# An eight-core decoder trunk: branch C's shift-free products moved to the opening, before the modulation's shift is known

## The edit

The program opens with branch C of unit (0, 0). Both x tiles are normalised into the space of x's second half (xh), and hT first gets xh * gsP without the shift, five of eight blocks on VectorE (H_DVE) and three on ScalarE. For that only the scale is needed, so modulation tiles 2 and 3 come first, through slots like all others. TensorE multiplies T_CX with this shift-free hT, and T_CG too; in between it makes modulation tiles 0 and 1. VectorE evicts p_cg raw. The shift's part of the gate is 32 one-column products (p_bc), added as the bias of the silu. Then hT is made again with the shift, and V starts, each of its blocks followed by one pooled product. Sixteen 512-column products of the ones tile, read by nobody (WARM), stand behind the two scale products. 1/rms of the two tiles is Ln and Exp on ScalarE. The carry of the pooled sums into the second half is corrected there by 32 more one-column products (p_bx, in an ordinary bank). Modulation tile 5 of layer 0 moves from behind C to the merge (M2).

The queues: x's second tile comes as two loads, kc 0 to 3 and 4 to 7; the small parameters (cols) are issued behind x's first tile; POOL issues its first four tiles when that first x tile has landed, not both; mask, identity, bias and states are issued once T_V has landed. pooled(), pooled_product() and the helpers hold the same operations as before where not shown.

```diff
+H_DVE = 5
+WARM = 16
...
-        at = {"A": (0, 4), "C": (0, 5), "M6": (1, 0), "M10": (1, 1)}
+        at = {"A": (0, 4), "M2": (0, 5), "M6": (1, 0), "M10": (1, 1)}
...
+        ada(0, 2)
+        ada(0, 3)
+        warm = self.rings["bank"][RINGS["bank"] - 1]
+        for _ in range(WARM):
+            e.matmul(warm[:, :].rearrange("p (a b) -> p a b", a=4), self.ones[:, :], self.ones[:, :].unsqueeze(1).broadcast_to([128, 4, 128]), start=True, stop=True)
+        for g in range(4):
+            w = slot("m", 0, 0, T_CX)
+            e.wait_ge(*landed("m", 0, 0, T_CX))
+            for ti, (c0, n, n_p) in enumerate(TILES[0]):
+                if g == 0:
+                    e.wait_ge(*at("hp_dve", ti, H_DVE - 1))
+                    e.wait_ge(*at("hp_act", ti, KC - 1))
+                bk = bank("p_cx", 0, 0, g, ti)
+                project(bk[:, 0:n], lambda kc: w[:, (kc * 4 + g) * 128:(kc * 4 + g + 1) * 128], c0, n).then_inc(S["p_cx"], 1)
+        ada(0, 0)
+        w = slot("m", 0, 0, T_CG)
+        e.wait_ge(*landed("m", 0, 0, T_CG))
+        for ti, (c0, n, n_p) in enumerate(TILES[0]):
+            for g in range(4):
+                if ti and g == 2:
+                    bk = bank("p_bc", ring="side")
+                    e.wait_ge(*at("hf_dve", 0, 0))
+                    for c in range(4):
+                        for kc in range(KC):
+                            ins = e.matmul(bk[:, c:c + 1], w[:, (c * 8 + kc) * 128:(c * 8 + kc + 1) * 128], self.shb[:, kc:kc + 1], start=kc == 0, stop=kc == KC - 1)
+                    ins.then_inc(S["p_bc"], 1)
+                bk = bank("p_cg", 0, 0, g, ti)
+                project(bk[:, 0:n], lambda kc: w[:, (g * 8 + kc) * 128:(g * 8 + kc + 1) * 128], c0, n).then_inc(S["p_cg"], 1)
+            if ti == 0:
+                ada(0, 1)
...
+                    if (l, h) == (0, 0):
+                        if blk == 0:
+                            e.wait_ge(S["pw_in"], 16)
+                        pooled_product((0, 0, blk % 4, blk // 4), 512)
...
+                if (l, h) == (0, 1):
+                    w = slot("m", l, h, T_CX)
+                    bk = bank("p_bx")
+                    e.wait_ge(*landed("m", l, h, T_CX))
+                    for c in range(4):
+                        for kc in range(KC):
+                            ins = e.matmul(bk[:, c:c + 1], w[:, (kc * 4 + c) * 128:(kc * 4 + c + 1) * 128], self.shb[:, kc:kc + 1], start=kc == 0, stop=kc == KC - 1)
+                    ins.then_inc(S["p_bx"], 1)
...
+        for ti, (c0, n, n_p) in enumerate(TILES[0]):
             for kc in range(KC):
                 square(0, 0, ti, kc)
-        for t in (2, 3):
-            e.wait_ge(S["wq_in%d" % t], 16)
-            e.activation(out=self.wq[t - 2][:, 0:2048].rearrange("p (a b) -> p a b", a=2), in_=self.xT[:, 4 * t - 8:4 * t - 6, HALF:SEQ], func=AF.Copy).then_inc(S["wqa"], 1)
-        e.wait_ge(*at("mod", 0, 1))
+            e.wait_ge(*at("p_sq", 0, 0, ti, KC - 1))
+            e.activation(out=self.nwb[:, 0:n], in_=got("side", "p_ms", 0, 0, ti)[:, 0:n], func=AF.Ln, bias=self.epsc[:, 0:1], scale=1.0 / D).then_inc(S["ln_first"], 1)
+            e.wait_ge(*at("ln_first", ti))
+            e.activation(out=self.rstd[:, c0:c0 + n], in_=self.nwb[:, 0:n], func=AF.Exp, scale=-0.5).then_inc(S["rstd_first"], 1)
+            e.wait_ge(*at("rstd_first", ti))
         e.wait_ge(S["d_mod"], 1)
-        for kc in range(4, KC):
-            e.wait_ge(*at("hx", 0, 0, 0, kc))
-            e.activation(out=self.hT[:, kc, 0:512], in_=got("tmp", "hx", 0, 0, 0, kc)[:, :], func=AF.Identity,
-                         bias=self.modT[:, 0, kc, 0:1], scale=self.gsP[:, kc:kc + 1]).then_inc(S["h"], 1)
-        for kc in range(KC):
-            shifted(0, 0, 1, kc)
+        for ti, (c0, n, n_p) in enumerate(TILES[0]):
+            for kc in range(H_DVE, KC):
+                e.wait_ge(*at("xh", ti, kc))
+                e.activation(out=self.hT[:, kc, c0:c0 + n], in_=self.xT[:, kc, HALF + c0:HALF + c0 + n], func=AF.Identity,
+                             bias=0.0, scale=self.gsP[:, kc:kc + 1]).then_inc(S["hp_act"], 1)
+        for g in range(4):
...
+        first_h(0)
+        e.wait_ge(*at("bc"))
+        for g in range(4):
+            first_gate(0, g)
+        first_gate(1, 0)
+        first_gate(1, 1)
+        first_h(1)
+        first_gate(1, 2)
+        first_gate(1, 3)
...
+                        t = tile("tmp", "yc_b", *k)
+                        e.wait_ge(*at("p_yc", *k))
+                        e.activation(out=t[:, :], in_=got("bank", "p_yc", *k)[:, :], func=AF.Identity,
+                                     bias=self.pbs[:, blk % 4:blk % 4 + 1], scale=self.col(O_PS + blk % 4)).then_inc(S["yc_b"], 1)
...
+        for ti, (c0, n, n_p) in enumerate(TILES[0]):
+            e.wait_ge(*at("rstd_first", ti))
+            for kc in range(KC):
+                e.tensor_tensor(out=self.xT[:, kc, HALF + c0:HALF + c0 + n], in0=self.xT[:, kc, c0:c0 + n], in1=self.rstd[:, c0:c0 + n], op=ALU.mult).then_inc(S["xh"], 1)
+            modulation(0, 2 + ti)
+        for ti, (c0, n, n_p) in enumerate(TILES[0]):
+            for kc in range(H_DVE):
+                e.wait_ge(*at("xh", ti, kc))
+                e.tensor_scalar(out=self.hT[:, kc, c0:c0 + n], in0=self.xT[:, kc, HALF + c0:HALF + c0 + n], scalar1=self.gsP[:, kc:kc + 1], scalar2=None,
+                                op0=ALU.mult).then_inc(S["hp_dve"], 1)
+        for g in range(4):
+            pooled(0, 0, g)
+
+        def raw_gate(ti, g):
+            c0, n, n_p = TILES[0][ti]
+            e.wait_ge(*at("p_cg", 0, 0, g, ti))
+            e.tensor_copy(out=self.rawg[:, g, c0:c0 + n], in_=got("bank", "p_cg", 0, 0, g, ti)[:, 0:n]).then_inc(S["cg_raw"], 1)
+
+        def first_h(ti):
+            c0, n, n_p = TILES[0][ti]
+            e.wait_ge(*at("p_cg", 0, 0, 3, ti))
+            for kc in range(H_DVE):
+                e.tensor_scalar(out=self.hT[:, kc, c0:c0 + n], in0=self.xT[:, kc, HALF + c0:HALF + c0 + n], scalar1=self.gsP[:, kc:kc + 1],
+                                scalar2=self.modT[:, 0, kc, 0:1], op0=ALU.mult, op1=ALU.add).then_inc(S["hf_dve"], 1)
+
         modulation(0, 0)
+        for g in range(4):
+            raw_gate(0, g)
         modulation(0, 1)
-        for t in (2, 3):
-            e.wait_ge(S["wq_in%d" % t], 16)
-            e.tensor_copy(out=self.wq[t - 2][:, 2048:4096].rearrange("p (a b) -> p a b", a=2), in_=self.xT[:, 4 * t - 6:4 * t - 4, HALF:SEQ]).then_inc(S["wqd"], 1)
-            modulation(0, t)
-        for kc in range(4):
-            e.wait_ge(*at("hx", 0, 0, 0, kc))
-            e.tensor_scalar(out=self.hT[:, kc, 0:512], in0=got("tmp", "hx", 0, 0, 0, kc)[:, :], scalar1=self.gsP[:, kc:kc + 1], scalar2=self.modT[:, 0, kc, 0:1],
-                            op0=ALU.mult, op1=ALU.add).then_inc(S["h"], 1)
-        for kc in range(KC):
-            scaled(0, 0, 1, kc)
+        e.wait_ge(*at("mod", 0, 1))
+        step(e.tensor_copy(out=self.shb[:, :], in_=self.modT[:, 0, 0:8, 0]), "d_mod")
+        first_h(0)
+        raw_gate(1, 0)
+        raw_gate(1, 1)
+        e.wait_ge(*at("p_bc"))
+        e.tensor_copy(out=self.bc[:, :], in_=got("side", "p_bc")[:, 0:4]).then_inc(S["bc"], 1)
+        raw_gate(1, 2)
+        raw_gate(1, 3)
+        first_h(1)
...
+                    if (l, h) == (0, 0):
+                        for blk, rows, c0 in batch:
+                            k = (0, 0, blk % 4, blk // 4)
+                            c0 = blk // 4 * 512
+                            e.wait_ge(*at("c_si", *k))
+                            e.wait_ge(*at("yc_b", *k))
+                            e.tensor_tensor(out=self.yb[1][:, blk % 4, c0:c0 + 512], in0=got("tmp", "yc_b", *k)[:, :], in1=self.rawg[:, blk % 4, c0:c0 + 512],
+                                            op=ALU.mult).then_inc(S["yc"], 1)
...
-            if k == ("a", 0, 0):
-                e.wait_ge(S["x_in1"], 16)
-            if k == ("m", 0, 0, T_V):
-                e.wait_ge(S["wq_in3"], 16)
+            if k == ("a", 0, 2):
+                e.wait_ge(S["x_in0"], 16)
             src = d["wa"][k[1], k[2], :, :] if k[0] == "a" else d["wm"][k[1], k[3], :, :]
             e.dma_start(out=self.slots[f % NSLOT][:, :], in_=src).then_inc(self.w_in[f % NSLOT], 16)
             if k == ("m", 0, 0, T_A):
                 e.dma_start(out=self.wsT[:, :, :], in_=d["sguw"][0, :, :, :]).then_inc(S["ws_in"], 16)
-            if k == ("m", 0, 0, T_A + 2):
+            if k == ("m", 0, 0, T_V):
...
+        e.dma_start(out=self.xT[:, :, 0:512], in_=xp[:, :, 0:512]).then_inc(S["x_in0"], 16)
         e.dma_start(out=self.colsT[:, :], in_=d["cols"][:, :]).then_inc(S["cols_in"], 16)
-        for ti in range(2):
-            e.dma_start(out=self.xT[:, :, 512 * ti:512 * ti + 512], in_=xp[:, :, 512 * ti:512 * ti + 512]).then_inc(S["x_in%d" % ti], 16)
-        for t in (2, 3):
```

(39 more changed lines are left out.)

211 lines of the change are left out of this document (133 added, 78 removed).

## The computation

```python
mod = silu(c) @ w_ada + b_ada
shift, scale, gate = split(mod, 3)
h = rmsnorm(x, norm_g) * (1 + scale) + shift
a_b, a_c, a_h, a_g, b_u, b_v, b_g, c_x, c_g, m_a, m_b, m_c = split(h @ w_in)
y_a = a_b * conv3(a_c * a_h) * silu(a_g)
y_b = spatial_gate(gelu(b_u), layernorm(gelu(b_v))) * silu(b_g)
pm  = trailing_mean(c_x, windows 2, 4, 8, 16) - c_x        # 128 channels per window
y_c = (pm @ pool_w + pool_b) * pool_scale * silu(c_g)
x   = x + gate * (merge(y_a, y_b, y_c, sigmoid(m_*)) @ w_out)
```

## Baseline

| | us |
|---|---|
| median of 3 runs | 2380.17 |
| profiled execution | 2378.65 |
| its span on the slowest core (7) | 2376.9 |
| spans of the eight cores | 2374.9 (core 2) to 2376.9 (core 7) |
| TensorE busy | 2317.3 |
| VectorE busy | 1625.9 |
| ScalarE busy | 855.8 |

### Its profile

How to read it: one execution, slowest core, us unless ns; L and a number is a source line. 1 busy time by engine, 2 the same in 40 slices (tenths; PEclk the granted TensorE clock), 3 DMA queues, 4 the chain that set the end, 5 groups by cost and what they waited for, 6 DMA issues and landing times.

```text
span 2376.9 us, 44012 instructions; the slowest of 8 cores (2374.9 to 2376.9 us)
## 1 busy us (share of the span) xinstructions
PE 2317.3 (97%) x14244; PEld 1296.1 (55%) x14244; DVE 1625.9 (68%) x3285; ACT 855.8 (36%) x1601; POOL 117.5 (5%) x211
## 2 busy tenths in 40 slices
PE   2999999999999999999999999999999999999997
PEld 1444446666644445666654444566664444466665
DVE  4675676866767667776676667776676766778775
ACT  3343233433324324343233333343333433334334
POOL 0000000000000000000000000000000000000002
PEclk9999999999999999999999999999999999999999
DMA  9964565654455355564454546455554444544453
GB/s 227 182 109 73 83 124 94 104 92 82 84 98 88 70 89 100 95 105 82 81 91 75 105 70 112 76 90 102 94 89 72 72 72 71 107 77 74 70 100 117
DMA packets 55469, 225.58 MB, mean 95 GB/s; under 512 B 14992, under 2 KB 23056, under 8 KB 31952
## 3 DMA queue, kind: packets, MB, share of 16 engines
q0 software_dynamic: 26928, 192.43, 48.3%
...
...
## 4 chain that ended last, share of the span: by engine, by line
PE 95%; DMA 2%; DVE 2%; issue 1%; ACT 0%; DVEq 0%; SPq 0%; POOL 0%; ACTq 0%; POOLq 0%
PE bk L542 65%; PE bk L692 14%; PE bk L710 8%; PE bk L592 5%; DMA sb_slot<-wa 1%; PE bk L737 1%; PE side L556 1%; DMA sb_xT<-xp 1%; PE bk L641 1%; PE bk L655 1%; DVE sb_tmp L1215 0%; DVE sb_tmp L928 0%; ACT sb_tmp L848 0%; PE side L699 0%; DVE sb_xT L1300 0%
## 5 line engine op out<-in xcount | busy, mean ns | idle before, releaser
L542 PE MATMUL bk<-sb_hT,sb_slot 128*128 128x512 bf16 (+2 forms) x8960 | 1658.8, 338 | 1.4 <-DVE sb_tmp L928 0.7
L542 PEld LDWEIGHTS bk<-sb_hT,sb_slot 128*128 128x128 bf16 x8960 | 873.0, 98 | 687.6 <-issue 6.1
L861 ACT ACTIVATE sb_tmp<-bk 128x512 f32<-128x512 f32 (+2 forms) x480 | 247.2, 515 | 694.9 <-PE bk L542 633.0
L1215 DVE SCALAR_TENSOR_TENSOR sb_tmp<-sb_tmp,bk 128x512 f32<-128x512 f32 (+2 forms) x480 | 277.3, 582 | 299.6 <-PE bk L692 257.0
L710 PE MATMUL bk<-sb_mg,sb_slot 128*128 128x512 bf16 (+2 forms) x1088 | 196.3, 343 | 0.0
L1321 POOL DMA_DIRECT2D sb_slot<-wm x160 | 85.2, 533 | 1930.4 <-PE bk L542 1402.9
L710 PEld LDWEIGHTS bk<-sb_mg,sb_slot 128*128 128x128 bf16 x1088 | 106.4, 98 | 88.7
L814 ACT ACTIVATE sb_tmp<-sb_zbuf,sb_colsT 128x512 f32<-128x512 f32 (+2 forms) x80 | 58.3, 729 | 225.6 <-DVE sb_zbuf L1074 225.6
L692 PE MATMUL bk<-sb_yB,sb_slot 128*128 128x384 bf16 (+2 forms) x640 | 137.8, 338 | 0.0
L692 PE MATMUL bk<-sb_yC,sb_slot 128*128 128x384 bf16 (+2 forms) x640 | 137.8, 338 | 0.0
L692 PE MATMUL bk<-sb_yA,sb_slot 128*128 128x384 bf16 (+2 forms) x640 | 137.8, 338 | 0.0
...
## 6 DMA issues: line engine op xcount, KB each, us to landing
...
sb_lnv<-lnv SPq DMA_DIRECT2D x8, 256.0 KB, 13.2
...
```

The lines of the kernel that those rows point to most:

```text
L542: ins = e.matmul(bk, weights(kc), self.hT[:, kc, c0:c0 + wd], start=kc == 0, stop=kc == KC - 1)
L861: e.activation(out=gt[:, 0:n], in_=got("bank", "p_gt", *k)[:, 0:n], func=AF.Tanh, scale=0.5).then_inc(S["gt"], 1)
L1215: e.scalar_tensor_tensor(out=gt[:, 0:n], in0=gt[:, 0:n], scalar=1.0, in1=got("bank", "p_br", *k)[:, 0:n], op0=ALU.add, op1=ALU.mult).then_ ...
```

## Expected

TensorE, busy 97% of 2376.9 us, bounds the kernel, so only start, tail or its own work can give time. T 29.0 plus 2336.2 gives span 2365.2; plus 3.3, time 2368.5 us, range 2363 to 2377.

## Timing with the edit

Run time stayed within half a per cent, down by 0.47%.

The changed kernel takes 2369.0 us (median), the one before 2380.1 in the same comparison; the ratio is 0.9953, with an interval of 0.994 to 0.9966. That is 11 us less, inside the 2% that count as no change. The profiled execution took 2369.88 over a span of 2367.9. In some executions, of the kernel before too, a die ran at a lower granted clock and the time was 4% and more longer; all medians, ratios and spans here leave these out, and with them the medians of the six executions are 2369.84 and 2380.57.

What follows compares the result with a forecast made beforehand.

Steps and rivals of the forecast that it cites:

- T: Opening: moment ScalarE starts the last four squares (kc 4 to 7) of x's second tile; predicted 29.0 us.
- T to CX: Opening: from T through squares, 1/rms, normalising, modulation and scalings to the first CX product; predicted 13.2 us.
- CX to A: From the first CX product to branch A, with CX, CG, V, modulations, gate bias and pooled products; predicted 46.6 us.
- the remainder: From branch A to the end: 2304.6 us before, less 29.2 for 136 products moved, plus 1.0 carry bias; predicted 2276.4.
- fourth rival: TensorE falls to 1.2 GHz again before CX or in a stall: 2.8 us more, time 2371.1; chance 0.06.
- queue's slow start: Opening: POOL's queue delivers its first packet 4.3 us behind its issue at about 13.1, giving 17.4 us.
- 15 of the last piece's 32 rows per engine are left: Load of x's second tile at 17.4 us: with 5 rows running ahead, 11 wait at 0.91 us each, 10.0 us.
- cover of 0.2 us only: Before modulation 1's product: VectorE's pooling and modulation 0's reader end at T + 35.2, the product wants T + 35.4.
- third rival: Pooling on VectorE or pooled evictions on ScalarE in V stall TensorE 3 to 6 us; time 2371 to 2374; chance 0.14.
- only a further 2 to 3 us would show in branch A: End of V: ScalarE leaves about 4.5 us late, hidden by seven banks worth 6.8 us; only further lateness shows.
- The first: Rival: x's last piece is not held, CX's tile is the bound; span 2362.3, time 2365.6 us; chance 0.25.
- The second: Rival: POOL's queue starts fast and meets all of x's last piece; T 45, time 2384 us; chance 0.08.

Runs made afterwards that it cites:

- pool_start: The changed kernel with POOL issuing its first four tiles at the very start, not waiting for x's first tile; 2385.6 us, ratio 1.0026 to the kernel before.
- rows_1k: The changed kernel with x's last piece loaded as two loads of 256 tokens, rows of 1 KB; 2381.1 us, ratio 1.0009 to the kernel before.

## Review

### Why the prediction was right, and where it wasn't

**The sum.** Predicted span 2365.2, measured 2367.9 on core 5: T 2.4 later (31.4 for 29.0), T to CX 13.2 for 13.2, CX to A 46.6 for 46.6, the remainder 2276.7 for 2276.4. The median is 2369.0 for 2368.5, closer than the span by luck: I added 3.3 us from span to median, and here it is 1.1, so the span's 2.7 too many and the offset's 2.2 too few nearly cancel. (The fourth rival's time is also off by 0.2 in itself: 2368.5 + 2.8 is 2371.3.)

**T.** The queue's slow start was right (17.4 predicted; the first packets came at 16.7 to 17.9), and so was one row to a packet, which pool_start and rows_1k show. The step that failed is "15 of the last piece's 32 rows per engine are left ... So 10 rows wait for a packet each, and one more on the slowest engine". From 17.4 on core 5 moved 162 rows by 20.0, 90 of them in the first half us, against 40 packets, and then only 25 more against 179 packets. So 12 rows per engine were left, not 15, and about 10 ran ahead or in the first turns, where I took 5: the average engine was through by 20. The engines are far from even, and the last one had rows left to about 30. Too many rows held and too even a share balanced to within 2.4 us, which is luck. T is a maximum over 16 engines on each of eight cores, 24.8 to 33.5 over two profiles of this kernel, and I priced it as an average plus one row.

**CX to A.** The sum was right by two cancelling parts. The three small products advance TensorE's stream by 0.81 to 0.82 each (58.64 to 59.46 for modulation 0) and not 1.0; and the "cover of 0.2 us only" ahead of modulation 1 was gone, 0.56 us of stall at 67.08. The third rival's mechanism thus exists, at a fraction of its price: with the stall in A below it is 1.3 us, not 3 to 6. The 13.8 of a warm CX and V was right: 14.23 with 0.5 of stall inside, and V with its pooled products 15.6 for 15.5.

**From A on.** "only a further 2 to 3 us would show in branch A" was wrong: there was no such margin, and on every core branch A stops once, as on core 7; VectorE, behind pooled outputs that it now makes up to 101.1, comes to branch A's first product only at 101.44:

```profile
105.79 10.52 PE L573 MATMUL bk<-sb_hT,sb_slot 128*128 128x512 bf16 x48 [0.71 <-DVE sb_tmp L1265]
```

The work taken away was sized right: TensorE's busy time from A to the end fell from 2288.2 to 2259.3 on core 7, by 28.9 for the 28.2 (29.2 less 1.0) of the prediction.

**The edit that I priced at nothing by not naming it.** Modulation tile (0, 5) from C to M2 stands in the diff and in no sentence of the prediction. It cost four of the eight cores 0.3 to 1.1 us in the profiled execution, 2.8 and slow products on a core of another. Asking for every moved tile what slot its successors now wait for would have shown it, since the order of before and of the change gives both.

**Rivals.** The first came near on core 2 (T = 25.15), where a tile and not x was late, modulation tile 3 by 1.78 us, and came true wherever the gate was later. The second needed pool_start to happen. The fourth happened in the merge instead of the opening, behind the late tile.
